# Row statistics, key transposes and both transform factors computed ahead of the modulation pairs

**Profiler page.** One profiled execution on the slowest core, in us unless ns is written; L12 is line 12 of the kernel. 1 busy time (PEld: TensorE's weight loads), 2 busy tenths in 40 slices (PEclk: granted clock), 3 DMA queues, 4 the chain that ended last, 5 costly groups with the idle time before them and its releaser, 6 DMA issues.

```text
span 383.9 us, 5886 instructions; the slowest of 8 cores (374.9 to 383.9 us)
## 1 busy us (share of the span) xinstructions
PE 344.7 (90%) x2234; PEld 296.9 (77%) x2234; DVE 255.8 (67%) x487; ACT 211.9 (55%) x410; POOL 45.2 (12%) x42
## 2 busy tenths in 40 slices
PE   0667999989799678879999999999999999999996
PEld 0534668867576465647768998999999999999996
DVE  4513338114866884682545896899999999798712
ACT  4723335837733433555478755967777767486200
POOL 0000001000021380000000002232222231000000
PEclk9957999989899988899999999999999999999999
DMA  6999979999959841999585493986787877749300
GB/s 173 294 303 271 286 164 231 327 302 237 344 177 251 314 164 26 302 332 329 192 246 192 105 307 122 350 233 232 229 236 211 232 224 230 227 130 341 103 12 20
DMA packets 30299, 86.39 MB, mean 225 GB/s; under 512 B 3312, under 2 KB 14208, under 8 KB 28096
## 3 DMA queue, kind: packets, MB, share of 16 engines
q1 hardware_dynamic: 29936, 83.76, 72.2%
q0 software_dynamic: 336, 2.26, 1.8%
HBM read 85.23 MB, written 0.79 MB: 224 GB/s over the span
## 4 chain that ended last, share of the span: by engine, by line
PE 52%; DVE 7%; ACT 3%; DMA 3%; issue 1%; DVEq 0%; ACTq 0%
PE bank L1344 29%; PE bank L1346 12%; PE bank L1442 4%; DMA ada<-in_w_ada 3%; DVE w_lo L805 2%; PE bank L1179 2%; PE bank L1343 2%; DVE h L1099 1%; DVE own L1120 1%; PE bank L1306 1%; PE bank L1471 1%; PE bank L1187 1%; DVE gu L1111 1%; DVE hf L957 1%; ACT w_hi L510 0%
## 5 line engine op out<-in xcount | busy, mean ns | idle before, releaser
L1344 PE MATMUL bank<-h,w_hi 128*128 128x388 f32 (+1 forms) x384 | 113.1, 365 | 0.7 <-DVE h L1099 0.5
L805 DVE TENSOR_TENSOR w_lo<-w_raw,w_hi 128x1024 fp32r<-128x1024 f32 x80 | 96.2, 1227 | 17.3 <-ACT w_hi L510 17.1
L510 ACT ACTIVATE w_hi<-w_raw 128x1024 fp32r<-128x1024 f32 x90 | 91.4, 1049 | 15.0 <-DMA w_raw<-in_weights 15.0
L1346 PE MATMUL bank<-h,w_lo 128*128 128x194 f32 (+1 forms) x336 | 85.2, 253 | 0.0
L1344 PEld LDWEIGHTS bank<-h,w_hi 128*128 128x128 f32 x384 | 70.3, 191 | 4.9 <-issue 2.8
L1346 PEld LDWEIGHTS bank<-h,w_lo 128*128 128x128 f32 x336 | 65.0, 193 | 0.1
L1344 PE MATMUL bank<-act_hl,w_hi 128*128 128x384 f32 x176 | 50.0, 358 | 0.0
L503 POOL TENSOR_TENSOR w_lo<-w_raw,w_hi 128x1024 fp32r<-128x1024 f32 x10 | 25.2, 2518 | 150.1 <-ACT w_hi L510 150.1
L1346 PE MATMUL bank<-act_hl,w_lo 128*128 128x192 f32 x168 | 42.1, 250 | 0.0
L1344 PEld LDWEIGHTS bank<-act_hl,w_hi 128*128 128x128 f32 x176 | 32.5, 188 | 0.0
L1346 PEld LDWEIGHTS bank<-act_hl,w_lo 128*128 128x128 f32 x168 | 32.1, 191 | 0.0
(11 more groups left out here) (195 smaller groups left out, 576.3 us busy)
## 6 DMA issues: line engine op xcount, KB each, us to landing
w_raw<-in_weights SPq DMA_DIRECT2D x90, 512.0 KB, 5.5
ada<-in_w_ada SPq DMA_DIRECT2D x16, 1024.0 KB, 8.2
pair<-in_w_ada SPq DMA_DIRECT2D x8, 1024.0 KB, 15.1
x_raw<-in_x_tok SPq DMA_DIRECT2D x8, 512.0 KB, 10.8
xw<-in_x_tok SPq DMA_DIRECT2D x4, 512.0 KB, 9.0
x_raw<-in_x_tok SPq DMA_DIRECT2D x8, 256.0 KB, 23.6
nb_s<-in_bias_s POOLq DMA_DIRECT2D x1, 1536.0 KB, 13.2
own<-in_xt_own SPq DMA_DIRECT2D x1, 768.0 KB, 13.9
```

The lines of the kernel that those rows point to most:

```text
L510: act.activation(w_hi[s][:], w_raw[s][:], ACT.Copy).then_inc(w_hi_ready, 1)
L805: dve.tensor_tensor(w_lo[s][:], w_raw[s][:], w_hi[s][:].bitcast(F32), ALU.subtract).then_inc(w_ready["dve"], 1)
L1344: last = pe.matmul(out[:, 0:2 * n], w[0], both, start=start, stop=stop)
L1346: last = pe.matmul(out[:, 0:n], w[1], hi, start=False, stop=False)
```

**Old kernel.**

| what | value |
|---|---|
| time, median of 3 runs | 389.26 us (386.14 to 394.12) |
| the profiled execution: time, span of its slowest core | 385.7 us, 383.9 us |
| spans of the eight cores | 374.9 to 383.9 us |
| TensorE (PE) busy | 344.7 us, 90% |
| VectorE (DVE) busy | 255.8 us, 67% |
| ScalarE (ACT) busy | 211.9 us, 55% |
| GpSimd (POOL) busy | 45.2 us, 12% |
| DMA | 86.39 MB, mean 225 GB/s |

**Reference program.**

```python
shift1, scale1, gate1, shift2, scale2, gate2 = split(silu(c) @ w_ada + b_ada)
h = rmsnorm(x, g_attn) * (1 + scale1) + shift1
u, q, k, v = split(h @ w_in)
f_out = einsum('btgc,gcd->btgd', Re(fft2(u over positions and 128 channels)), w_fmix)
a_out = neighbourhood_attention(rmsnorm(q), rmsnorm(k), v, rpb)     # window of 8 rows x 16 columns
x = x + gate1 * (concat(rmsnorm(f_out), rmsnorm(a_out)) @ w_o)
h2 = rmsnorm(x, g_ffn) * (1 + scale2) + shift2
return x + gate2 * ((silu(h2 @ w_gate) * (h2 @ w_up)) @ w_down)
```

**Patch.**

- The five window tiles are gone. The twelve class tiles of x are the first large fetches, ahead of the modulation pairs. Each is squared, rooted and scaled in place as it lands, and the keys' columns are transposed out of it into `xn`. Its rows are ordered such that the first 48 of a sample tile are key rows.
- The class sums and angle sums (`class_sums`, `angle_sums`) run between these transposes, ahead of the first pair product. The table `ts` is copied by GpSimd and no longer multiplied by the row statistics.
- The second factor's results are copied as they are into `hf`, and GpSimd multiplies them by `coef1` later, after `h` is ready.
- Modulation blocks 8 to 13 have six buffers: 8, 11, 12 and 13 where x was, 9 and 10 in the ring of two. Blocks 14 to 23 use the ring of two as before.
- In the part of keys and queries, TensorE's list holds no transform sums, and modulation blocks 12 to 14 move up in it.

```diff
--- before.py
+++ after.py
@@ -60,7 +60,7 @@
 
 WEIGHTS_AT = (4, 6, 8, 10, 0, 1, 2, 3, 5, 7, 9, 11)
 
-WINDOW_TILES = ((0, 0, 128), (1, 128, 128), (2, 256, 128), (TS, 384, 128), (TS + 1, 512, KEYS - 512))
+KEY_ROWS_S, KEY_ROWS_P = KEYS_S // 8, KEYS_P // 8
 
 PAIRS = KT // 2
 
...
@@ -194,8 +195,9 @@
         tab2_p = at("tab2_p", [128, 2, STEPS_S, CLASSES_P])
 
 
-        pair = [at(f"pair{i}", [128, KT, 2, 256], off=E + 16384 * i if i < PAIRS - 1 else ADA) for i in range(PAIRS)]
-        ada = {a: at(f"ada{a}", [128, 2048], off=ADA + 8192 * (a % ADA_RING)) for a in range(ADA_GROUP, ADA_UNITS)}
+        pair = [at(f"pair{i}", [128, KT, 2, 256], off=o) for i, o in enumerate((ADA, E, E + 16384, ADA))]
+        ada_at = {8: X, 9: ADA, 10: ADA + 8192, 11: X + 8192, 12: X + 16384, 13: X + 24576}
+        ada = {a: at(f"ada{a}", [128, 2048], off=ada_at.get(a, ADA + 8192 * (a % ADA_RING))) for a in range(ADA_GROUP, ADA_UNITS)}
...
@@ -291,9 +293,8 @@
         K_BANK = (5, 0, 2, 5)
         Q_BANK = (7, 6, 7, 6)
         V_BANK = (0, 1, 2, 3, 4)
-        T1_BANK = (7, 7, 7, 7, 0, 7)
-        T2_BANK = (1, 0, 1, 0, 5, 5)
-        T2_ORDER = (0, 1, 4, 2, 3, 5)
+        T1_BANK = (2, 3, 2, 3, 2, 3)
+        T2_BANK = (4, 5, 6, 4, 5, 6)
         S_BANK, T_BANK, U_BANK, AV_BANK, F_BANK = (0, 1), (2, 3), 5, 6, 4
...
@@ -301,12 +302,16 @@
         D_BANK = (4, 5, 6, 7, 2, 3, 0, 1)
 
 
-        ADA_WITH = {8: (10,), 9: (11,), 10: (12,), 11: (13,), 12: (14,), 13: (15,), 14: (16,), 15: (17,), 17: (18,),
-                    18: (19, 20), 19: (21, 22), 20: (23,)}
+        ADA_WITH = {9: (14,), 10: (15,), 13: (16,), 15: (17,), 17: (18,), 18: (19, 20), 19: (21, 22), 20: (23,)}
+
 
         def ada_load(a):
 
-            return ada_in[a % ADA_RING], 16 * ((a - ADA_GROUP) // ADA_RING) + 16
+            if a in ada_in:
+                return ada_in[a], 16
+            if a < 14:
+                return ada_ring_in[a - 9], 16
+            return ada_ring_in[a % ADA_RING], 16 * ((a - 14) // ADA_RING) + 32
...
@@ -362,15 +367,12 @@
 
         def take_fourier(eng, c, done):
 
-            per, n, r, cols = (2, OWN_S, SAMPLE, slice(0, OWN_S)) if c < 4 else (4, OWN_P, PROMPT, slice(OWN_S, OWN))
-            for i in range(per):
-                k = 2 * c + i if c < 4 else 4 * (c - 4) + i
-                out = hf[:, k, :, cols]
-                part = bank[:, T2_BANK[c], 2 * n * i:2 * n * i + 2 * n].rearrange("p (c n) -> p c n", c=2)
-                if eng is nc.scalar:
-                    eng.activation(out, part, ACT.Copy, scale=scalar_of(coef1, k, r)).then_inc(done, 1)
-                else:
-                    eng.tensor_scalar(out, part, scalar_of(coef1, k, r), None, ALU.mult).then_inc(done, 1)
+            out = hf[:, 2 * c:2 * c + 2, :, 0:OWN_S] if c < 4 else hf[:, 4 * c - 16:4 * c - 12, :, OWN_S:OWN]
+            part = bank[:, T2_BANK[c]].rearrange("p (k c n) -> p k c n", c=2, n=OWN_S if c < 4 else OWN_P)
+            if eng is nc.scalar:
+                eng.activation(out, part, ACT.Copy).then_inc(done, 1)
+            else:
+                eng.tensor_copy(out, part).then_inc(done, 1)
...
@@ -411,7 +413,14 @@
                         sp.dma_start(pair[i][:, :, m], part).then_inc(pair_in[i], 16)
 
                 def load_ada(a):
-                    sp.wait_ge(ada_used, PAIRS if a < ADA_GROUP + ADA_RING else PAIRS + a - ADA_GROUP - 1)
+                    if a == 8:
+                        sp.wait_ge(ada_used, PAIRS - 1)
+                    elif a < 11:
+                        sp.wait_ge(ada_used, PAIRS)
+                    elif a < 14:
+                        sp.wait_ge(h_ready, KT)
+                    else:
+                        sp.wait_ge(ada_used, PAIRS + a - 12 if a < 16 else PAIRS + a - 9)
                     sp.dma_start(ada[a][:], w_ada[a]).then_inc(ada_load(a)[0], 16)
...
@@ -430,36 +439,40 @@
                                  ).then_inc(w_in[slot_of(n)], 16)
 
                 sp.dma_start(vec[:], vec_t).then_inc(vec_in, 16)
-                for m, (t, _, n) in enumerate(WINDOW_TILES):
-                    sp.dma_start(xw[m][0:n], x_tok[t, 0:n]).then_inc(xw_in[m], 16)
-                load_pair(0)
-                load_w(UV[0])
-                for i in range(1, PAIRS):
-                    load_w(UV[i])
-                    load_pair(i)
-                sp.dma_start(cs[:], dft_c).then_inc(cs_in, 16)
-                load_w(UK[0])
+                load_x(0)
                 for a in range(TS):
                     sp.dma_start(ts_raw[16 * a:16 * a + 16], tab_s[:, a, 0:OWN_S + CLASSES_S].rearrange("(b j) n -> b j n", j=8)
                                  ).then_inc(tab_in, 16)
-                for e in range(2):
-                    for a in range(TP):
-                        part = tab_p[:, a, 0:OWN_P + CLASSES_P].rearrange("(b q l) n -> l b q n", q=TP, l=2)[e]
-                        sp.dma_start(tp_raw[64 * e + 16 * a:64 * e + 16 * a + 16], part).then_inc(tab_in, 16)
+                    if a == 3:
+                        load_x(1)
+                load_x(2)
+                sp.dma_start(cs[:], dft_c).then_inc(cs_in, 16)
+                for t in range(3, TS):
+                    load_x(t)
+                    if t > 5:
+                        for a in range(TP):
+                            e = t - 6
+                            part = tab_p[:, a, 0:OWN_P + CLASSES_P].rearrange("(b q l) n -> l b q n", q=TP, l=2)[e]
+                            sp.dma_start(tp_raw[64 * e + 16 * a:64 * e + 16 * a + 16], part).then_inc(tabp_in, 16)
+                for t in range(TS, TT):
+                    load_x(t)
+                for i in range(PAIRS):
+                    if i == PAIRS - 1:
+                        sp.wait_ge(ada_used, 1)
+                    load_pair(i)
+                    load_w(UV[i])
+                sp.wait_ge(tab2_ready, 6)
+                load_w(UK[0])
+                load_w(UK[1])
+                load_ada(8)
+                sp.wait_ge(t2_done, len(T2_BANK))
                 sp.dma_start(wf[:], w_fmix.rearrange("g c d -> c g d")).then_inc(wf_in, 16)
-
-                sp.wait_ge(ada_used, PAIRS - 1)
-                for t in range(6):
-                    load_x(t)
-                load_w(UK[1])
                 load_w(UK[2])
-                for a in range(ADA_GROUP, ADA_GROUP + ADA_RING):
+                load_ada(9)
+                load_ada(10)
+                load_w(UK[3])
+                for a in (11, 12, 13):
                     load_ada(a)
-                load_w(UK[3])
-
-                sp.wait_ge(m1_ready, 2 * KT)
-                for t in range(6, TT):
-                    load_x(t)
                 for n in range(UQ[0], UNITS):
                     if n == UO:
                         sp.wait_ge(t2_done, len(T2_BANK))
@@ -480,10 +493,29 @@
                 pool.affine_select(out=ident[:], in_=ident[:], compare_op=ALU.not_equal, fill=1.0, base=0,
                                    pattern=[[-1, 128]], channel_multiplier=1).then_inc(consts, 1)
 
+                pool.wait_ge(tab_in, 16 * TS)
+                for e in range(2):
+                    pool.tensor_copy(ts[:, 0:TS, CLASSES_S * e:CLASSES_S * e + CLASSES_S],
+                                     ts_raw[:, :, OWN_S * e:OWN_S * e + CLASSES_S]).then_inc(ts_ready, 1)
+                pool.wait_ge(sel_ready, 4)
+                pool.wait_ge(tabp_in, 32 * TP)
+                for l in range(2):
+                    for e in range(2):
+                        rows, c = slice(64 * l, 64 * l + 64), 16 * l + 8 * e
+                        pool.wait_ge(ts_ready, 2 + 2 * l + e)
+                        pool.tensor_copy(ts[rows, TS:TT, c:c + CLASSES_P], tp_raw[rows, :, OWN_P * e:OWN_P * e + CLASSES_P]
+                                         ).then_inc(ts_ready, 1)
+                pool.wait_ge(ts_ready, 6)
                 for k in range(KT):
                     pool.wait_ge(h_ready, k + 1)
                     pool.tensor_copy(h_tail[:, k], h[:, k, :, 512:KEYS]).then_inc(tail_ready, 1)
-                pool.wait_ge(t1_done, 4)
+                for k in range(KT):
+                    pool.wait_ge(hf_act, 3)
+                    pool.wait_ge(hf_dve, 3)
+                    pool.wait_ge(coef1_ready, k // 2 + 1)
+                    for r, c in PARTS:
+                        pool.tensor_scalar(hf[:, k, :, c], hf[:, k, :, c], scalar_of(coef1, k, r), None, ALU.mult).then_inc(hf_scaled, 1)
+                pool.wait_ge(ada_used, PAIRS + 5)
                 pool.memset(qz[:], 0.0).then_inc(zeroed, 1)
                 pool.memset(qb[:], 0.0).then_inc(zeroed, 1)
...
@@ -525,21 +557,40 @@
                 act.activation(stat[:, 1, 0:1], eps_t[:], ACT.Sqrt)
...
-                for m in range(len(WINDOW_TILES)):
-                    square_window(m)
-                    if m:
-                        act.wait_ge(w_turned, m)
-                        take_window(nc.scalar, m - 1, 0, xn_act)
```

(246 more changed lines are left out.)

217 lines of the change are left out of this document (47 added, 170 removed).

**Predicted.** The prediction took TensorE's in-order list, waiting on fetches, its own work, late modulation blocks and vector hand-offs, to bound the first 165 us. Its sum, 15 - 14.9 - 4.3 - 6, about -10 us, gave 379 us, range 370 to 391.

**Effect.** The edit cost 2.7% of the run time.

The changed kernel takes 398.01 us (median of 4 runs, 396.62 to 398.57) against 388.6 us of the kernel before beside it: a ratio of 1.0271, 95% interval 1.0238 to 1.0304. It is slower, by about 10 us; the ratio goes by fast runs alone, which is why it isn't quite the quotient of the two medians. The profiled run's slowest core has a span of 396.2 us, against 383.9 us.

A forecast was written before the change was run, and what follows sets the result against it.

The forecast's parts named there:

- The start of the values: Front of the kernel: first pair product moves from 22.1 to about 37 us, values from 31.3 to about 46 us.
- 13 us of fetches: Front: class tiles ahead of the first pair are 3.93 MB more to fetch, 13 us at 303 GB/s.
- 2 us for the list of transposes and sums: Front, before the first pair: TensorE's transposes and transform sums, perhaps at the lower clock, add some 2 us.
- From the values to the keys: Value products: no waits of note until the keys at 69.05 us, so the keys begin near 84 us.
- What the sums return in the key part: Keys and queries: 6.4 us of class sums and 8.5 us of angle sums leave, counted as 14.9 us off.
- The six buffers: Keys and queries: six buffers should end 4.3 us of waits for modulation blocks.
- The whole given back: Keys and queries: sums 14.9 us, buffers 4.3 us and fewer hand-offs 6 us, all taken off the time.
- 6 us of fewer hand-offs: Key and query stages: fewer hand-offs through VectorE and ScalarE return idle time and clock, an estimated 6 us.
- The way to the other side: Front list at half clock takes 10 us more, attention still waits for modulation ring and bias tables: about 393 us.

**Why the prediction was wrong.**

**The main cause of the loss.** The change is slower by about 10 us (ratio 1.0271), mainly because the class and angle sums cost 14.1 us in front of the first pair product, where TensorE's in-order list makes everything wait for them, and had cost 5.6 us among keys and queries, where they filled waits. Both are measured by leaving the sums out, with the tables and copies that belong to them: of the changed kernel that gave a ratio of 0.9908, of the kernel before 0.9856. The difference, 8.5 us, is most of the loss. Measured a second time, the changed kernel had a ratio of 1.0331; by that the sums cost 16.4 us in front, and the difference is 10.8 us.

**The start of the values (predicted 46 us, measured 66.06).** This step failed. The prediction charged the front 13 us of fetches and 2 us for the list of transposes and sums. The 2 us are the term that was mis-sized. With the sums left out of the changed kernel the pair product begins at 40.58 us; with them it begins at 59.35 us, 18.8 us later. The fetch term was short as well, by 5 us: 22.1 and 13 make 35 us, not 40.58. The prediction took the sums' 14.9 us (18.5 us in the rows of the kernel before, with the waves and the prompt group's angle sums) to leave for a stretch in which TensorE mostly idles. In the window it cites for that, 15 to 30 us, TensorE was already busy for 8.89 of 15 us. In the changed kernel it idles only until the fourth tile is scaled, at 20.36 us, and the first class sums need just these four tiles. From there to 59.35 us, 31.18 of 38.99 us are busy, and 4.30 us of the rest are a wait for a tile that VectorE scaled late, behind the tables of the sums. An engine's idle time before data arrive can't be spent on work that needs these data. The size of the list, once it is counted from 20 us on, could have been read from the rows of the kernel before.

**From the values to the keys.** No change was forecast here, and this held: 37.7 us before, 37.05 after.

**What the sums return in the key part (predicted 14.9 us).** This failed too. With the sums alone out of the kernel before, the stretch from keys to attention shrinks by 4.4 us (86.27 to 81.84), while TensorE's busy time falls by 14.8. The prediction subtracted busy time of the engine that the chain did not always run on; the waits for squared queries (5.5 to 10.7 us) and for modulation blocks (4.3 to 8.4 us) grew in its place.

**The six buffers (predicted 4.3 us).** They returned nothing. With the buffers undone, and the fetch order that went with them, the changed kernel had a ratio of 1.0237, against 1.0271 and 1.0331 with them, and the stretch from keys to attention took 61.00 us instead of 63.42. The waits for modulation blocks that they were to end are gone in that stretch either way, but for 0.8 us.

**The whole given back (predicted 14.9 + 4.3 + 6 = 25 us, measured 23, or 19 as a mean of the eight cores).** The stretch from keys to attention went from 86.27 to 63.42 us, so the total came fairly close, by terms that did not hold: that is luck. Without sums on both sides it goes from 81.84 to 63.95 us: 17.9 us come from the rest of the change, for which the prediction had its 6 us of fewer hand-offs. As the buffers bring none, the likeliest giver is that x is no longer fetched and squared a second time in this stretch. Its 6.29 MB no longer stand in the queue between the weights; in the kernel before without sums the first modulation block of this part came 6.9 us late behind them. In that kernel ScalarE's list waits in this stretch 15.8 us for weight units and 9.5 us for tiles of x, and squares eleven of these, 11.6 us; one wait for weights, 6.8 us, ends at 118.50 us, just ahead of the squared queries for which TensorE has been waiting 6.6 us. In the changed kernel none of this is in the stretch. No run isolates the fetch or the squares, so this is argued and not shown.

**The clock.** The way to the other side that the prediction named was the front at half clock, 10 us more. It is real and smaller. With idle matmuls in the waits, the class sums fell from 1037 to 598 ns each, values began 3.9 us earlier, and the ratio was 1.0219: 2.0 us less than by the 1.0271 of the changed kernel, 4.4 us less than by its 1.0331. Not all of the front ran slow: the angle sums took 382 ns each, less than the 412 ns of the kernel before. The prediction also wanted the attention part to keep waiting for its ring; that part needed no such reason, since the late start alone, 34 us at the keys less 23 us given back, makes 11 us at the head of attention and 12 us at the end of the profiled span.

**The order of the list.** Where the first pair product alone was put ahead of the last sums, with all work kept, it began 6.8 us and the values 3.8 us earlier than in the changed kernel beside it. It was TensorE's turn that was late, not the pair's data.

**What to carry to other kernels.**

Before work is moved into an engine's idle time, ask when its inputs are there, and what stands behind it in that engine's list: the idle time counts only from the last input to the next entry's data. Busy microseconds taken out of a stretch with waits are worth what the stretch shrinks by, and two runs that leave the work out show this, one with the rest in the old order and one in the new. When a total comes out right, check the terms: here 23 us came back where 25 were forecast, but the sums gave 4.4 us of their 14.9 and the buffers nothing of their 4.3.

**What the runs showed of the hardware.**

The granted clock of the changed kernel reads 1.00 from the start to 45 us, yet a 128x512 class sum takes 1061 ns at 21 us and at 36 us. Pair products have the same shape (32 columns of weights, 512 moving), and in the kernel before they took 1061 ns where the record gives 0.50 (22 to 26 us) and 592 ns where it gives 1.00 (35 to 37 us). So TensorE ran at 1.2 GHz at 21 and 36 us, and the record said 2.4. The duration of a known shape is the better witness early in a run:

```profile
22.00:25.00 3.00, 3.00 (x17) 0.45 (x9) 0.66 (x1) 1.62 (x3) 0.00 (x0) 1.00 1.04 233
...
36.50:40.20 3.70, 3.60 (x17) 0.55 (x16) 1.66 (x4) 1.71 (x4) 0.00 (x0) 1.00 1.10 361
...
53.90:57.20 3.30, 3.30 (x18) 0.60 (x17) 0.51 (x1) 1.13 (x2) 0.00 (x0) 0.55 0.86 282
```

These are windows of the changed kernel, one for each pair of class sums (columns as in the earlier trace rows); only the third has a low clock on record, and its sums take about as long as the others. The Trainium skill, page "TensorE: Matmul & The Clock Gate", section "Part 1: The HAM clock gate", says that "the default state is throttled, and activity releases the throttle". The trace agrees: the class sums stand behind waits of 2.7, 2.9, 4.3 and 2.1 us and are slow, and with such waits filled they take 598 ns.

The same kernel before had medians of 388.6, 384.53 and 385.62 us on three occasions, 1% apart, and the changed kernel ratios of 1.0271 and 1.0331 to it on two. A difference of 10 us is safe against that as a ratio to a run beside it; one of 2 us is not, as these two ratios differ by 2.3 us.
